# Forgetting attention: scores as three fp32r passes in place of one fp32 matmul

**Profile.** The page is one execution under the profiler, slowest core; times in us unless marked ns, Lnnn a source line. Parts: engine busy times, 40 slices in busy tenths (PEclk is TensorE's granted clock), DMA queues, the critical chain, the costliest instruction groups (busy, mean ns, idle before and its releaser), DMA issues.

```text
span 1581.6 us, 20015 instructions
## 1 busy us (share of the span) xinstructions
PE 1557.9 (99%) x7656; PEld 1305.2 (83%) x7656; DVE 741.6 (47%) x948; ACT 575.5 (36%) x887; POOL 519.1 (33%) x448
## 2 busy tenths in 40 slices
PE   7999999999999999999999999999999999999998
PEld 7878888888888888888898888888888888888886
DVE  4342666557543333322276878633446433333224
ACT  5223444323533222222275775322236322322121
POOL 2880002410288067278010802681003770000000
PEclk9999999999999999999999999999999999999999
DMA  7542122222455345344221211443223453242231
GB/s 204 165 139 80 54 81 54 95 79 85 155 148 145 106 126 153 117 149 160 80 94 54 81 53 57 147 137 113 97 89 94 130 149 106 82 117 93 94 106 53
DMA packets 189297, 170.91 MB, mean 108 GB/s; under 512 B 20656, under 2 KB 161968, under 8 KB 189232
## 3 DMA queue, kind: packets, MB, share of 16 engines
q1 hardware_dynamic: 181168, 144.84, 30.2%
q0 software_dynamic: 8064, 25.20, 5.1%
HBM read 167.91 MB, written 2.10 MB: 107 GB/s over the span
## 4 chain that ended last, share of the span: by engine, by line
PE 94%; ACT 3%; DVE 1%; POOL 1%; issue 1%; DMA 0%; DVEq 0%; ACTq 0%; POOLq 0%
PE bank L1850 29%; PE bank L1852 28%; PE bank L1851 28%; PE bank L2052 1%; PE bank L1970 1%; POOL sq_x L732 1%; PE bank L2065 1%; PE bank L2011 0%; PE bank L2099 0%; ACT w_hi L867 0%; PE bank L2077 0%; PE bank L2076 0%; PE bank L2075 0%; PE bank L2141 0%; DVE w_lo L1260 0%
## 5 line engine op out<-in xcount | busy, mean ns | idle before, releaser
L1850 PE MATMUL bank<-h_hi,w_hi 128*128 128x512 f32 (+1 forms) x1504 | 564.4, 375 | 4.2 <-DVE w_lo L1260 1.9
L1852 PE MATMUL bank<-h_hi,w_lo 128*128 128x512 f32 (+1 forms) x1504 | 558.5, 371 | 0.0
L1851 PE MATMUL bank<-h_lo,w_hi 128*128 128x512 f32 (+1 forms) x1504 | 558.4, 371 | 0.0
L1260 DVE TENSOR_TENSOR w_lo<-raw,w_hi 128x2048 fp32r<-128x2048 f32 (+1 forms) x146 | 304.0, 2082 | 305.5 <-ACT w_hi L867 305.3
L1850 PEld LDWEIGHTS bank<-h_hi,w_hi 128*128 128x128 f32 x1504 | 283.4, 188 | 56.6 <-issue 3.1
L1852 PEld LDWEIGHTS bank<-h_hi,w_lo 128*128 128x128 f32 x1504 | 283.3, 188 | 49.5
L1851 PEld LDWEIGHTS bank<-h_lo,w_hi 128*128 128x128 f32 x1504 | 283.6, 189 | 46.3
L867 ACT CAST w_hi<-raw 128x2048 fp32r<-128x2048 f32 (+1 forms) x145 | 244.0, 1683 | 210.6 <-PE bank L1852 210.5
L787 POOL TENSOR_SCALAR mod_raw<-mod_raw,c_silu 128x512 f32<-128x512 f32 x96 | 175.4, 1827 | 45.0 <-DMA mod_raw<-in_mod_w 41.4
L790 POOL TENSOR_TENSOR mod_acc<-mod_acc,mod_raw 128x512 f32<-128x512 f32 x96 | 153.7, 1601 | 8.2
L1850 PE MATMUL bank<-w_hi,act_hi 128*128 128x512 f32 x352 | 137.7, 391 | 0.0
(11 more groups left out here) (367 smaller groups left out, 1849.0 us busy)
## 6 DMA issues: line engine op xcount, KB each, us to landing
raw<-in_w_in SPq DMA_DIRECT2D x102, 512.0 KB, 4.5
mod_raw<-in_mod_w POOLq DMA_DIRECT2D x96, 256.0 KB, 3.2
raw<-in_w_ffn_in SPq DMA_DIRECT2D x44, 512.0 KB, 5.0
raw<-in_w_gate SPq DMA_DIRECT2D x22, 512.0 KB, 4.0
raw<-in_w_up SPq DMA_DIRECT2D x22, 512.0 KB, 5.3
raw<-in_w_down SPq DMA_DIRECT2D x20, 512.0 KB, 4.2
raw<-in_w_ffn_out SPq DMA_DIRECT2D x20, 512.0 KB, 4.2
raw<-in_w_out SPq DMA_DIRECT2D x8, 512.0 KB, 4.5
```

Of the source, the lines that this page charges most:

```text
L1260: ins = dve.tensor_tensor(w_lo[s][:, cols], raw[s][:, cols], w_hi[s][:, cols].bitcast(F32), ALU.subtract)
L1850: pe.matmul(o, st_hi, mv_hi, start=first, stop=False)
L1851: pe.matmul(o, st_hi, mv_lo, start=False, stop=False)
L1852: return pe.matmul(o, st_lo, mv_hi, start=False, stop=last)
```

**Timings so far.**

| what | value |
|---|---|
| median of 3 runs | 1584.72 us (1583.41 to 1585.06) |
| the profiled execution: own time, span | 1583.35 us, 1581.6 us |
| granted TensorE clock | 0.999 |
| PE busy, share of the span | 1557.9 us, 99% |
| DVE busy | 741.6 us, 47% |
| ACT busy | 575.5 us, 36% |
| PE's share of the chain that ended last | 94% |
| weight loads (PEld), mean of one | 188 to 189 ns |
| attention stage, 151 to 293 us: PE, DVE, ACT busy | 142.0, 90.7, 63.6 us |
| score matmuls in it: first and last start | 151.7 and 278.7 us |

**Reference program.**

```python
q = heads(q) * (HEAD_DIM ** -0.5)
c = jnp.cumsum(log_sigmoid(f_logit + b_f), axis=1)
def block(i):                      # queries 128*i ... 128*i + 127
    s = jnp.einsum('bhqd,bhkd->bhqk', qi, k)
    s = s + ci[..., None] - c[:, :, None, :]
    s = jnp.where(k_pos[None, :] <= q_pos[:, None], s, -jnp.inf)
    p = jax.nn.softmax(s, axis=-1)
    return jnp.einsum('bhqk,bhkd->bhqd', p, v)
```

**Modification.** For each head, hi and lo parts of queries and keys are made: the hi parts by two ScalarE copies into buffers of their own, the lo parts by two VectorE subtractions in place over q_t and k_t. Head 0's are made ahead of the loop, head h+1's in the turns i = 1 and i = 2 of head h. The score matmul becomes three_passes of the same width, and the first task of a head waits for both lo parts.

```diff
--- before.py
+++ after.py
@@ -172,6 +172,12 @@
 
         q_t = at("q_t", A + 0, [P, HEADS, TOK])
         k_t = at("k_t", A + 16, [P, HEADS, TOK])
+
+
+        q_lo = at("q_lo", A + 0, [P, HEADS, TOK], F32R)
+        k_lo = at("k_lo", A + 16, [P, HEADS, TOK], F32R)
+        q_hi, k_hi = ([at(f"{name}{h}", A + kb, [P, TOK], F32R) for h, kb in enumerate(kbs)] for name, kbs in (
+            ("q_hi", (40, 44, 16, 18, 20, 22, 20, 22)), ("k_hi", (42, 46, 48, 50, 16, 18, 16, 18))))
         v_sgu = at("v_sgu", A + 16, [P, NT, D])
         gates = at("gate_a", A + 32, [P, 2 * KD, TOK])
         u_act = at("u_act", A + 48, [P, 2, TOK])
@@ -346,6 +352,7 @@
         c_ready, mod_zero, mod_b_in, mod_summed = sems("c_ready", "mod_zero", "mod_b_in", "mod_summed")
         mod_w_in = sems("mod_w_in0", "mod_w_in1")
         mod_read, mod_out = sems("mod_read", "mod_out")
+        att_hi_done, att_qk_done = sems("att_hi_done", "att_qk_done")
 
         row_mm, row_lin, row_ln, row_ready, rows_turned, cols_ready = sems(
             "row_mm", "row_lin", "row_ln", "row_ready", "rows_turned", "cols_ready")
@@ -1017,6 +1024,19 @@
             split(n_va + 1)
             act.wait_ge(row_lin, 1)
             softplus_tail()
+
+            def query_hi_part(h):
+
+                wait_emptied(act, n_q + h // 2, h % 2)
+                act.copy(q_hi[h][:], q_t[:, h, :]).then_inc(att_hi_done, 1)
+
+            def key_hi_part(h):
+
+                wait_emptied(act, n_k + h // 2, h % 2)
+                act.copy(k_hi[h][:], k_t[:, h, :]).then_inc(att_hi_done, 1)
+
+            query_hi_part(0)
+            key_hi_part(0)
             for c in range(2):
                 for j in range(2):
                     if c + j > 0:
@@ -1053,8 +1073,12 @@
                         take(n - 1, 1, gates[:, 2 * h - 1, :], STILL, ACT.Tanh, 0.5)
                 if i < 2:
                     split(n + 1, part=i)
+                if i == 1 and h + 1 < HEADS:
+                    query_hi_part(h + 1)
                 if i == 2:
                     take(n, 0, gates[:, 2 * h, :], STILL, ACT.Tanh, 0.5)
+                    if h + 1 < HEADS:
+                        key_hi_part(h + 1)
             pt_hi_part(len(ATT_TASKS) - 1)
             take(n_vs - 1, 1, gates[:, 2 * KD - 1, :], STILL, ACT.Tanh, 0.5)
             act.preload_act_table(ACT.Gelu_apprx_tanh)
@@ -1451,6 +1475,14 @@
             for j in range(2):
                 split(n_va + j + 1, chunk_pace(1))
 
+            def query_key_lo_parts(h):
+
+                dve.wait_ge(att_hi_done, 2 * h + 1)
+                dve.tensor_tensor(q_lo[:, h, :], q_t[:, h, :], q_hi[h][:].bitcast(F32), ALU.subtract).then_inc(att_qk_done, 1)
+                dve.wait_ge(att_hi_done, 2 * h + 2)
+                dve.tensor_tensor(k_lo[:, h, :], k_t[:, h, :], k_hi[h][:].bitcast(F32), ALU.subtract).then_inc(att_qk_done, 1)
+
+            query_key_lo_parts(0)
             for s in range(len(ATT_TASKS) + 3):
                 if s >= 3 and ATT_TASKS[s - 3][1] == NT - 1:
                     dve.wait_ge(pv_done, ATT_TASKS[s - 3][0] + 1)
@@ -1475,6 +1507,8 @@
                                       pt_blocks(pt_hi, i1).bitcast(F32), ALU.subtract).then_inc(pt_lo_done, 1)
                 if s < len(ATT_TASKS) and i in (1, 2):
                     split(n_g + h + 1, part=i - 1)
+                if s < len(ATT_TASKS) and i == 2 and h + 1 < HEADS:
+                    query_key_lo_parts(h + 1)
                 if s < len(ATT_TASKS) and i == NT - 1:
                     dve.wait_ge(v_hi_done, h + 1)
                     dve.tensor_tensor(v_lo[:, :, P * h:P * h + P], v_att[:, :, P * h:P * h + P], v_hi[:, h % 2, :, :].bitcast(F32),
@@ -2049,7 +2083,10 @@
                     h, i = ATT_TASKS[s]
                     w, b = P * (i + 1), 4 + s % 2
                     wait(pe, score_added, s - 1)
-                    pe.matmul(bank[:, b, 0:w], q_t[:, h, P * i:P * i + P], k_t[:, h, 0:w], start=True, stop=True)
+                    if i == 0:
+                        pe.wait_ge(att_qk_done, 2 * h + 2)
+                    qs = slice(P * i, P * i + P)
+                    three_passes(bank[:, b, 0:w], q_hi[h][:, qs], q_lo[:, h, qs], k_hi[h][:, 0:w], k_lo[:, h, 0:w], True, True)
                     pe.matmul(bank[:, b, P * i:w], ident_r[:], mask_qk[:], start=False, stop=True,
                               skip_group_check=True).then_inc(score_ready, 1)
                     quarter(n_g + h, i)
```

**Forecast.** TensorE was taken to bound the kernel and its attention stage, with VectorE close behind at one place per head. 1584.7 us - 1.2 (three passes) + 5.3 (stalls behind VectorE's subtractions) = 1588.8 us, range 1583.0 to 1592.0.

**Effect.** Run time went up by 0.53%.

The kernel with the change takes 1592.81 us (median of 5 runs, 1591.53 to 1593.36), the kernel before 1583.63 us (5 runs): ratio 1.0053, 95% interval 1.0042 to 1.0064. By the ratio it is slower by about 8.4 us; 1588.8 us was forecast, with a range up to 1592.0.

A forecast was written before the change was run, and what follows sets the result against it.

The forecast's parts named there:

- no full quarter: Score matmuls on TensorE: four passes to three saves only 0.15 us a head, since narrow passes cost more per column.
- 0.75 us of stall: TensorE at the 512-wide task's transposes: 0.6 us waiting for the scaling plus some 0.15 for the weight load, in seven heads.
- the scaling ends at 219.35, while TensorE is there at about 218.75: 512-wide task: VectorE's scaling, moved by 1.25 us from 218.11, ends after TensorE is ready for its transposes; 0.6 us stall.
- the transposes that then run slower: 512-wide task on TensorE: the transposes' weight load, now behind the scaling, adds some 0.15 us a head.
- the sum of the prediction: Whole kernel: 1584.7 us, less 1.2 for the passes in eight heads, plus 5.3 for stalls in seven, gives 1588.8.

**Why the prediction failed.**

**What the passes give: the size right, its place not.** The forecast said that three fp32r passes and the mask would take 2.25 us a head where the fp32 matmuls and the mask take 2.4, so 0.15 us saved, 1.2 us in all, and no full quarter. With the subtractions moved to a place where VectorE had been idle, the stretch from the first score to the end of the attention took 137.34 us in place of 138.58, 1.24 us less, and the kernel 1582.60 us against 1584.72 (ratio 0.999, 0.9981 to 1.0). But the scores and masks themselves save next to nothing: 2.44 us a head in place of 2.46. At 128 columns the three passes and the mask take 0.47 us where the fp32 matmul and the mask took 0.29, at 512 columns 0.83 in place of 0.92. What got shorter is the step ahead of them: from the transposes to a score it is 0.36, 0.14 and 0.24 us in place of 0.43, 0.22 and 0.33, three times in a head, 0.24 us, of which some 0.05 is lost again in the projections. Why these steps are shorter was not tried. That the sum came out at 1.2 us is luck: the passes of the scores took 2.15 us a head, not the 1.95 that they take in the product with V.

The Trainium skill, "FP8 and Floating Point Precision", section TensorE Precision Notes, says that true fp32 makes four passes through the array. Four to three would be a saving of a quarter, and the traces show it at no width: 0.12 of 0.76 us at 384 columns, 0.09 of 0.92 at 512, a loss at 128.

**The main cause: VectorE's two subtractions a head, late in a full queue. That it is they was right.** The forecast gave them 0.75 us of stall in each of seven heads, 5.3 us; they cost 9.2 us in the attention stretch (146.56 us against 137.34 with them one turn earlier), from which the 1.2 us of the passes come off. With the passes but without the subtractions the kernel took 1582.66 us; with the subtractions at their place but the old fp32 matmul, and nothing waiting for their results, it took 1592.81 us, as slow as the change itself. The first of these has ScalarE's copies and the passes, and they cost nothing. Moving the subtractions by one turn removed the whole loss.

**The failed step: "the scaling ends at 219.35, while TensorE is there at about 218.75", hence 0.75 us a head.** I took the scaling of the 512-wide task's probabilities on VectorE as the last thing that their transposes on TensorE wait for, and read the slack from its end (218.11) to the transposes (218.91). The transposes also wait until VectorE has read the transposed probabilities of the task before out of PSUM bank 6, and in VectorE's order that comes behind the scaling. In the kernel before:

```profile
218.03 0.55 DVE L1474 TENSOR_TENSOR pt_lo<-bank,pt_hi 128x384 fp32r<-128x384 f32 x1
```

This read ran from 218.03 to 218.58, so that 0.33 us were left and not 0.8; as PE starts some 0.14 us behind its release, the true slack was about 0.2 us. Of the 1.2 us added per head about 1.0 therefore goes through, and with the old matmul and all the extra work a head without other delays took 17.66 us from first score to first score in place of 16.62. The wait is in the source, two lines above the transposes, and the row stood in the trace right behind the scaling. The run in which bank 6 is read ahead of the scaling confirms it: with the old matmul and all the extra work, the kernel took 1589.16 us, 5.4 us above the kernel before, in place of 8.1. That this is nearly the 5.3 us that I had forecast for a wait on the scaling alone is luck: in a head without other delays that wait costs 0.5 us and not 0.75 (0.45 for the scaling itself, 0.06 and not 0.15 for the transposes that then run slower), in the first it costs nothing, and in three heads 0.4 us come on top that have another cause, told below.

**A second wait not foreseen: the first score of the next head.** In the changed kernel TensorE stood still at another place than I said. The first score of a head is issued directly behind the transposes of task 2 of the head before, and it needs k_lo, the lo part of its keys, which VectorE finished at 219.48 while TensorE was there at about 218.2. I had looked at this wait for head 0 only, whose parts are made ahead of the loop. This wait and that for bank 6 do not add up: they are the same delay of the same queue, which is seen at whichever comes first. From first score to first score a head takes 16.62 us before and 16.44 with the subtractions one turn earlier, but, in heads without other delays, 17.61 in the changed kernel and 17.66 with the old matmul, where no score waits for k_lo. So VectorE's queue sets the pace, and what the three passes save on TensorE is spent waiting. With the subtractions put ahead of the weight split (1593.41 us) the delay was spread over bank 6, the projection's weights and a shorter wait for k_lo.

**Sizes that differ from head to head.** The distance from the transposes of task 2 to the next score grew from 0.82 to 1.75 us over the heads. It is short in the first, where VectorE has no finished head to copy yet (0.6 us). In three heads q_lo took 1.10 us in place of 0.68, while GpSimd scaled a gate at the same time (the two timelines, DVE and then POOL):

```profile
234.65 1.22 DVE L1284 TENSOR_TENSOR w_lo<-raw,w_hi 128x1024 fp32r<-128x1024 f32 x1
235.78 1.10 DVE L1481 TENSOR_TENSOR q_lo<-q_t,q_hi 128x512 fp32r<-128x512 f32 x1
236.80 0.68 DVE L1483 TENSOR_TENSOR k_lo<-k_t,k_hi 128x512 fp32r<-128x512 f32 x1
```

```profile
234.66 2.56 POOL L809 TENSOR_SCALAR gate_a<-gate_a 128x512 f32<-128x512 f32 x1 [117.83 <-ACT gate_a L954]
```

Those 0.4 us, three times, were not in the sum of the prediction either: about 1.2 us. Not every VectorE instruction beside GpSimd takes longer. The split of the weights runs from 234.65 and took its usual 1.22 us, k_lo its 0.68; it is the second in the row, q_lo, that took 1.10. With the subtractions ahead of the split q_lo is first and took 0.69, and k_lo, now second, took 1.10. GpSimd's instruction took 2.55 us where the split was first, 2.03 where q_lo was, and 1.50 where no VectorE instruction with two inputs from SBUF ran beside it. So it seems to wait for the first one, and the second one for it. With the subtractions one turn earlier each took 0.69 us at most in every head, and the add that then follows the split, with one of its inputs in PSUM, its usual 0.68.

The Trainium skill, "SBUF — State Buffer", section SBUF: two separate sides, has VectorE instructions with two SBUF inputs and GpSimd instructions that read SBUF lock each other out of a shared pair of ports. By that rule GpSimd is held up by the split, and q_lo, which has two such inputs, until GpSimd is done; the trace agrees with the first (2.55 in place of 1.50 us) and in part with the second, as q_lo ended at 236.88 and GpSimd's instruction is shown to 237.22. No run leaves the GpSimd instruction out, so that the overlap is the cause is likely but not shown.

One further head lost 0.3 us: there ScalarE's cast of the first transposed block began 0.55 us behind the last product with V in place of 0.26, in the changed kernel and in the one with the old matmul. Why stays open.

**What to carry to other kernels.**

- When work is added to an engine that is off the critical path, its slack is that of the first result behind the new work that a bounding engine waits for, and buffers it frees count as results. List every wait ahead of the consumer's instruction and find for each the row that releases it; the last one sets the slack, and the row that you happen to follow need not be it.
- A share of 47% busy says nothing on this: the same 1.2 us a head cost 8 us in one turn and nothing one turn earlier, where the queue showed a hole of 1.2 to 1.5 us.
- In an in-order queue, swapping two pieces of work that run back to back in a turn that is too long only chooses which consumer waits. A move that puts work into a hole is worth something: reading bank 6 while VectorE idled for ScalarE took the stretch from 146.95 to 143.27 us. The Trainium skill, "TensorE: Matmul & The Clock Gate", section Architectural detail: the array is 16× 32×32, not 1× 128×128, calls the queues of ScalarE and VectorE strict FIFO; the run with the subtractions ahead of the weight split agrees: TensorE then waited seven times for the weights' lo part, 3.9 us in all by the starts, and the kernel took 1593.41 us against 1592.81.

**What was not expected of the hardware.**

Three fp32r passes with a mask are slower than one fp32 matmul with a mask at 128 columns (0.47 against 0.29 us), even at 256 (0.50 against 0.49 us), and faster at 384 and 512 (0.64 against 0.76, 0.83 against 0.92 us). The step from transposes to such a score is 0.07 to 0.09 us shorter with the passes (0.14 against 0.22 us behind two transposes). Behind one VectorE instruction that runs beside a GpSimd instruction of 2.03 to 2.55 us, a subtraction of 128x512 from SBUF took 1.10 us in place of 0.68, in three heads.
